# Idle products ahead of the first projection, slot 10 freed by halves, another order of the first pair's chunks, and a last pair written out

## What was changed

1. TensorE multiplies a tile of ones by itself eight times before it waits for the first frames; the result is not used. The last piece of the first projection's loads is split in two.
2. Slot 10 is loaded in two halves: its second half after the fourth of the eight steps of the last part of the output projection, its first half after the last step.
3. The first pair takes its up chunks in the order 0, 1, 4, 5, 2, 3, 6, 7: chunks 0 and 1 hold the first rows of the one half of the columns, 4 and 5 the same rows of the other half. The second half of the gathering and the transposition of the gates come two and three chunks later. The second pair's chunks are loaded in the same order, the first four in two or three pieces.
4. The last pair is written out behind the loop: each of its chunks is a transfer of its own, the last one in four quarters, which now hold the columns' first half in the first two; two of the combinations are put between the third and the last quarter's products, and the third is done by halves behind a copy by halves. The columns of the weights in memory are put in the order that this needs.
5. The separate counters for the later transfers of a pair are replaced by one for the last chunk.

```diff
 
-    HALVED, SINGLES = 3, 10
-    TWO_LOADS = [int(sum(3 if j < HALVED else 2 if j < SINGLES else 1.5 for j in (2 * d, 2 * d + 1))) for d in range(TWOS)]
-
-    FIRST_PIECES = (0, 1, 2, 4, KD)
+
+
+    FIRST_ORDER = (0, 1, 4, 5, 2, 3, 6, 7, 8, 9, 10, 11)
+    SECOND_PIECES = {0: (0, 1, 2, 4), 1: (0, 2, 4), 4: (0, 2, 4), 5: (0, 2, 4)}
+    SINGLES, LATE_SLOT = 10, 10
+    TWO_LOADS = [int(sum(1 + (j == LATE_SLOT) + (len(SECOND_PIECES[j]) - 1 if j in SECOND_PIECES else 1 if j < SINGLES else 0.5)
+                         for j in (2 * d, 2 * d + 1))) for d in range(TWOS)]
+
+    FIRST_PIECES = (0, 1, 2, 4, 6, KD)
     GAIN_COLS = 3 * KD
+    FILLING = 8
 
     with ExitStack() as ctx:
...
@@ -421,8 +428,12 @@
             first_chunk(8)
             sp.wait_ge(slot_used, MIX_CHUNKS - 1)
             first_chunk(9)
-            sp.wait_ge(slot_used, MIX_CHUNKS)
-            first_chunk(10)
+            for i, part in enumerate((slice(SLOT_COLS // 2, SLOT_COLS), slice(0, SLOT_COLS // 2))):
+                if i == 0:
+                    sp.wait_ge(half_used, 1)
+                else:
+                    sp.wait_ge(mixed, 2 * TILES)
+                sp.dma_start(slots[LATE_SLOT][:, part], chunk(LATE_SLOT)[:, part]).then_inc(two_in[LATE_SLOT // 2], 16)
             sp.wait_ge(routed, TILES)
             first_chunk(11)
...
@@ -430,62 +441,54 @@
 
                 sp.wait_ge(slot_used, q * PAIR_CHUNKS + (MIX_CHUNKS - PAIR_CHUNKS + j + 1))
 
-            def credit(d):
-
-
-                for arrived in ((), (), (fifth_in,), (seventh_in,), (ninth_in,), (tenth_half_in, *quarters_in))[d]:
-                    sp.sem_inc(arrived, 16)
-
             def second_pair():
-                for j in range(HALVED):
-                    for i in range(2):
-                        if i == 0:
-                            sp.wait_ge(half_used, j + 1)
+                halves = 1
+                for place, j in enumerate(FIRST_ORDER[:SINGLES]):
+                    pieces = SECOND_PIECES.get(j, (0, 4))
+                    for c0, c1 in zip(pieces, pieces[1:]):
+                        if c1 < 4:
+                            halves += 1
+                            sp.wait_ge(half_used, halves)
                         else:
-                            wait_used(1, j)
-                        part = slice(i * SLOT_COLS // 2, (i + 1) * SLOT_COLS // 2)
+                            wait_used(1, place)
+                        part = slice(c0 * SLOT_COLS // 4, c1 * SLOT_COLS // 4)
                         sp.dma_start(slots[j][:, part], chunk(PAIR_CHUNKS + j)[:, part]).then_inc(two_in[j // 2], 16)
-                for j in range(HALVED, SINGLES):
-                    wait_used(1, j)
-                    sp.dma_start(slots[j], chunk(PAIR_CHUNKS + j)).then_inc(two_in[j // 2], 16)
                 for d in range(SINGLES // 2, TWOS):
                     wait_used(1, 2 * d + 1)
                     sp.dma_start(two_slots[d], two_chunks(TWOS + d)).then_inc(two_in[d], 16)
-                for d in range(TWOS):
-                    credit(d)
+                sp.sem_inc(eleventh_in, 16)
 
             def pair(q, p):
                 for d in range(TWOS):
                     wait_used(q, 2 * d + 1)
                     sp.dma_start(two_slots[d], two_chunks(p * TWOS + d)).then_inc(two_in[d], 16)
-                    credit(d)
+
+                sp.sem_inc(eleventh_in, 16)
 
             def pair_before_last():
                 q = PAIRS - 2
                 for d in range(TWOS - 1):
                     wait_used(q, 2 * d + 1)
                     sp.dma_start(two_slots[d], two_chunks(q * TWOS + d)).then_inc(two_in[d], 16)
-                    credit(d)
-                for j, done in ((PAIR_CHUNKS - 2, two_in[TWOS - 1]), (PAIR_CHUNKS - 1, quarters_in[0])):
+                for j, done in ((PAIR_CHUNKS - 2, two_in[TWOS - 1]), (PAIR_CHUNKS - 1, eleventh_in)):
                     wait_used(q, j)
                     sp.dma_start(slots[j], chunk(q * PAIR_CHUNKS + j)).then_inc(done, 16)
-                for arrived in (tenth_half_in, *quarters_in[1:]):
-                    sp.sem_inc(arrived, 16)
 
             def last_pair():
                 q = PAIRS - 1
-                for d in range(2):
-                    wait_used(q, 2 * d + 1)
-                    sp.dma_start(two_slots[d], two_chunks(q * TWOS + d)).then_inc(two_in[d], 16)
-                for d, arrived in ((2, ((two_in[2],), (fifth_in,))), (3, ((two_in[3],), (seventh_in,))),
-                                   (4, ((two_in[4],), (ninth_in,))), (5, ((two_in[5], tenth_half_in), quarters_in))):
-                    for i in range(2):
-                        wait_used(q, 2 * d + i)
-                        src = chunk(q * PAIR_CHUNKS + 2 * d + i)
-                        size = SLOT_COLS // len(arrived[i])
-                        for k, done in enumerate(arrived[i]):
-                            part = slice(k * size, (k + 1) * size)
-                            sp.dma_start(slots[2 * d + i][:, part], src[:, part]).then_inc(done, 16)
+                for j in range(PAIR_CHUNKS):
+                    wait_used(q, j)
+                    src = chunk(q * PAIR_CHUNKS + j)
+                    if j == PAIR_CHUNKS - 2:
+                        arrived = two_in[j // 2], tenth_half_in
+                    elif j == PAIR_CHUNKS - 1:
+                        arrived = quarters_in
+                    else:
+                        arrived = (odd_in if j % 2 else two_in)[j // 2],
+                    size = SLOT_COLS // len(arrived)
+                    for k, done in enumerate(arrived):
+                        part = slice(k * size, (k + 1) * size)
+                        sp.dma_start(slots[j][:, part], src[:, part]).then_inc(done, 16)
 
...
@@ -709,12 +712,16 @@
                             act.wait_ge(bdown_used, 1)
                     else:
                         act.wait_ge(slot_used, pair_used(q))
-                    nc.scalar.activation(Y[:, n * N:(n + 1) * N], psum[:, DOWN_BANKS[n]], ACT.Copy).then_inc(y_ready, 1)
+                    parts = ((0, N // 2, y_half), (N // 2, N, y_ready)) if last and n == 1 else ((0, N, y_ready),)
+                    for lo, hi, ready in parts:
+                        nc.scalar.activation(Y[:, n * N + lo:n * N + hi], psum[:, DOWN_BANKS[n], lo:hi], ACT.Copy
+                                             ).then_inc(ready, 1)
 
             pair(0)
             pair(1, bdown=True)
-            with act.Fori(2, PAIRS) as q:
+            with act.Fori(2, PAIRS - 1) as q:
                 pair(q)
+            pair(PAIRS - 1, last=True)
             with act.If(overflowing(act)):
                 further_blocks(act, lambda r, p: pair(r + PAIRS))
 
...
@@ -1056,6 +1063,11 @@
                 n = src.shape[0]
                 return pe.transpose(dst, src, ident[0:n, 0:n])
 
+
+
+            pe.wait_ge(ones_ready, 1)
+            for _ in range(FILLING):
+                pe.matmul(psum[:, 4, 0:P], ones, ones, start=True, stop=True)
 
             for i, k in enumerate(reversed(range(KD))):
                 if i in FIRST_PIECES:
...
@@ -1222,6 +1234,8 @@
                         pe.wait_ge(cat_ret, t + 1)
                     mm = pe.matmul(psum[:, MIXED_BANKS[c]], catT[:, k, t * P:(t + 1) * P],
                                    w_out_sb[n][:, k], start=i == 0, stop=i == KD - 1)
+                    if c == 3 and i == KD // 2 - 1:
+                        mm.then_inc(half_used, 1)
                 if i == KD - 1:
                     mm.then_inc(mixed, 1)
 
...
@@ -1371,20 +1384,22 @@
                     mm = turn(psum[:, TURN_BANKS[i], k * P:(k + 1) * P], sig[:, k * P:(k + 1) * P])
                 mm.then_inc(act_turned, 1)
 
-            def wait_chunk(q, j, first):
+            def wait_chunk(q, j, first, last, own):
 
                 if first:
                     if j % 2 == 0:
-                        pe.wait_ge(two_in[j // 2], 32)
-                    return
-                arrived = (*(two_in[j // 2] if j % 2 == 0 else None for j in range(5)), fifth_in, two_in[3], seventh_in,
-                           two_in[4], ninth_in, two_in[5], None)[j]
-                if arrived is not None:
-                    pe.wait_ge(arrived, q * 16 + 16 * (TWO_LOADS[j // 2] - 1 if j % 2 == 0 else 0))
-
-            def pair(q, p, first=False, second=False, own=False):
+                        pe.wait_ge(two_in[j // 2], 48 if j == LATE_SLOT else 32)
+                elif j % 2 == 0:
+                    pe.wait_ge(two_in[j // 2], q * 16 + 16 * (TWO_LOADS[j // 2] - 1))
+                elif last and j < PAIR_CHUNKS - 1:
+                    pe.wait_ge(odd_in[j // 2], 16)
+                elif not last and not own and j == PAIR_CHUNKS - 1:
+                    pe.wait_ge(eleventh_in, q * 16)
+
+            def pair(q, p, first=False, second=False, own=False, last_pair=False):
                 half = UP_CHUNKS // 2
-                for j in range(UP_CHUNKS):
```

(70 more changed lines are left out.)

## The program it belongs to

```python
x = x + jnp.concatenate([o_ret, o_swa, o_mem], axis=-1) @ w_out[l]
x = x + moe_ffn(rms_norm(x, g_ffn[l]), w_router[l], b_router[l], w_up[l], b_up[l], w_down[l], b_down[l])
...
def expert_block(args):
    e, tok, gate = args
    xb = h_pad[tok]
    hu = xb @ w_up[e] + b_up[e]
    x_glu, x_lin = jnp.split(hu, 2, axis=-1)
    x_glu = jnp.minimum(x_glu, SWIGLU_LIMIT)
    x_lin = jnp.clip(x_lin, -SWIGLU_LIMIT, SWIGLU_LIMIT)
    act = x_glu * jax.nn.sigmoid(SWIGLU_ALPHA * x_glu) * (x_lin + 1.0)
    y = act @ w_down[e] + b_down[e]
    return y * gate[:, None].astype(y.dtype)
```

## Where the time went without the edit

| what | value |
|---|---|
| median of 3 executions | 1036.49 us (1036.4 to 1037.47) |
| the profiled execution, its time | 1035.9 us |
| its span | 1033.7 us |
| TensorE busy | 997.6 us (97%) |
| DMA, mean over the span | 411 GB/s, 424.94 MB |
| DMA in the 40 equal slices of the span | 368 400 242 243 368 335 428 433 427 ... 429 268 GB/s |
| TensorE's waits for weights of the experts | 22.5 us in 12 waits of the down products, 3.4 us in 7 of the up products |
| TensorE's wait for the first frames | 4.8 us, once |

### Its profile

How to read it: one execution, slowest core, us unless ns; L and a number is a source line. 1 busy time by engine, 2 the same in 40 slices (tenths; PEclk the granted TensorE clock), 3 DMA queues, 4 the chain that set the end, 5 groups by cost and what they waited for, 6 DMA issues and landing times.

```text
span 1033.7 us, 10934 instructions
## 1 busy us (share of the span) xinstructions
PE 997.6 (97%) x4494; PEld 386.7 (37%) x4494; DVE 202.8 (20%) x486; ACT 114.4 (11%) x230; POOL 12.8 (1%) x26
## 2 busy tenths in 40 slices
PE   8999999999999999999999999899998989999998
PEld 4446553434343434333333334232333324232332
DVE  0456132121111211212121211112111211112012
ACT  2426111010000001010101000000000000000000
POOL 0200000000000000000000000000000000000000
PEclk9999999999999999999999999999999999999999
DMA  9955889999999999999999999999999999999996
GB/s 368 400 242 243 368 335 428 433 427 419 432 429 431 435 431 427 434 435 430 431 435 431 427 434 435 430 430 436 431 427 434 435 430 430 436 430 425 432 429 268
DMA packets 22609, 424.94 MB, mean 411 GB/s; under 512 B 3617, under 2 KB 4385, under 8 KB 6721
## 3 DMA queue, kind: packets, MB, share of 16 engines
q1 hardware_dynamic: 22208, 424.17, 96.4%
q10 hardware_dynamic: 384, 0.54, 0.1%
HBM read 423.65 MB, written 1.05 MB: 411 GB/s over the span
## 4 chain that ended last, share of the span: by engine, by line
PE 70%; DMA 28%; another core or an unknown queue 1%; DVE 0%; issue 0%; ACT 0%; POOLq 0%; SPq 0%; POOL 0%; DVEq 0%
PE psum L1433 31%; DMA everything<-in_w_moe 28%; PE psum L1467 15%; PE psum L1090 4%; PE psum L1314 4%; PE psum L1353 4%; PE psum L1223 3%; PE psum L1057 3%; PE psum L1304 2%; PE psum L1065 2%; PE psum L1082 1%; PE psum L1073 1%; PE psum L1362 0%; DMA everything<-in_x_turned 0%; PE psum L1325 0%
## 5 line engine op out<-in xcount | busy, mean ns | idle before, releaser
L1433 PE MATMUL psum<-everything 128*64 128x512 f32 x2048 | 463.7, 598 | 3.6 <-DMA everything<-in_w_moe 3.4
L1467 PE MATMUL psum<-everything 128*64 128x512 f32 x1024 | 227.8, 595 | 22.5 <-DMA everything<-in_w_moe 22.5
L1433 PEld LDWEIGHTS psum<-everything 128*64 128x64 f32 x2048 | 137.9, 136 | 297.3 <-issue 286.4
L1467 PEld LDWEIGHTS psum<-everything 128*64 128x64 f32 x1024 | 72.2, 137 | 164.9 <-issue 148.9
L736 DVE TENSOR_TENSOR everything<-psum,everything 128x512 f32<-128x512 f32 (+1 forms) x38 | 25.0, 663 | 342.8 <-PE psum L1314 332.5
L1022 DVE TENSOR_SCALAR everything<-psum 128x512 f32<-128x512 f32 x32 | 22.1, 692 | 344.9 <-PE psum L1433 344.9
L1314 PEld LDWEIGHTS psum<-everything 128*128 128x128 f32 x480 | 55.8, 191 | 24.3 <-issue 24.3
L1353 PE MATMUL psum<-everything 128*128 128x512 f32 x128 | 64.2, 606 | 0.0
L693 ACT ACTIVATE everything<-everything 128x512 f32<-128x512 f32 x32 | 20.2, 631 | 390.4 <-DVE everything L1022 390.4
L1314 PE MATMUL psum<-everything 128*128 128x128 f32 x480 | 61.5, 281 | 0.0
L1090 PE MATMUL psum<-everything 128*128 128x512 f32 x96 | 42.1, 594 | 0.0
(11 more groups left out here) (158 smaller groups left out, 296.4 us busy)
## 6 DMA issues: line engine op xcount, KB each, us to landing
everything<-in_w_moe SPq DMA_DIRECT2D x80, 4096.0 KB, 43.0
everything<-in_w_moe SPq DMA_DIRECT2D x27, 2048.0 KB, 15.6
everything<-in_w_moe SPq DMA_DIRECT2D x8, 1024.0 KB, 8.4
everything<-in_w_in SPq DMA_DIRECT2D x3, 2048.0 KB, 26.0
everything<-in_w_out SPq DMA_DIRECT2D x2, 2048.0 KB, 10.1
everything<-in_w_mem_kv SPq DMA_DIRECT2D x1, 2048.0 KB, 17.2
everything<-in_w_moe SPq DMA_DIRECT2D x4, 512.0 KB, 36.5
everything<-in_w_in SPq DMA_DIRECT2D x1, 1024.0 KB, 8.3
```

What stands on the lines that cost most here:

```text
L1433: mm = pe.matmul(psum[r:r + SLOTS, bank], XT[:, k, r:r + SLOTS], weights[i][:, column:column + N], start=k == 0 and not first, stop=k == K ...
L1467: mm = pe.matmul(psum[r:r + SLOTS, DOWN_BANKS[n]], actT[:, 2 * i + k, r:r + SLOTS], slot[:, column:column + N], start=i == 0 and k == 0, s ...
```

## Measured

About level: a run takes 0.29% less time than it did.

The changed kernel takes 1033.80 us (median of 10 executions, 1032.54 to 1035.58) where the kernel before takes 1037.14 us (median of 10). The ratio is 0.9971 with a 95% interval of 0.9961 to 0.9981, so by this ratio it is faster by 3.0 us (2.0 to 4.0 us; the two medians lie 3.3 us apart), not by the 5.7 us forecast, and it lies above the range.

A forecast was written before the change was run, and what follows sets the result against it. The prediction took TensorE to bound the opening and the weight transfers to bound the experts' stage from about 136 us. Its terms, 1.7 + 2.2 + 1.8 = 5.7 us, gave 1030.8 us, range 1028.8 to 1033.0 us.

The forecast's parts named there:

- the opening: TensorE before 136 us: full pace from the first true product, 1.7 us earlier, with no other wait to swallow it.
- the middle: Hole in the transfers, 126.5 to 134.6 us: slot 10 freed by halves starts chunk 11 3.2 us earlier; net 2.2 us.
- the end: Behind the last transfer: with single chunks TensorE waits for the last quarter; about 1027.2 us for 1029.0 us, 1.8 us.
- the first give-back: Behind the hole: the next pair's first pieces wait for TensorE again and give back about 1 us.
- The strongest way to a slower kernel: Transfers run ahead, second pair's finer pieces leave holes, written-out last pair stalls on new code: 1039.0 us; slower 0.04.

## Review

### Why the prediction was wrong

The prediction was right in direction and wrong in size: 5.7 us were forecast, 3.0 us were measured. It summed three parts: the opening (idle products, so that TensorE's first products run at full pace), the middle (a slot loaded by halves, which fills a hole in the transfers) and the end (the last pair written out). Each was then timed alone on the kernel before: the opening brought 1.7 us (1.7 forecast), the middle 0.7 us (2.2 forecast), the end 1.0 us (1.8 forecast), each give or take about 1 us; together 3.4 us, which agrees with the whole. The main cause of the outcome is that the bytes brought forward in the middle are for the most part given back, while the opening's gain comes through in full. The end falls short by less, and what it brings has another reason than the forecast one.

**The opening was forecast to bring 1.7 us, with the full pace from the first true product: timed alone the size held, the place only in part.** In the kernel before, TensorE's first true products ran at half pace until 8.3 us, and the chain from there to the first pair has hardly a wait that is not TensorE's own work (0.3 us and 0.2 us on VectorE). With eight idle products ahead of them and nothing else of the change but one more piece of loads, TensorE began the first pair at 137.93 us instead of 139.41 us and the kernel took 0.9984 of the time before (0.9975 to 0.9993). Taken out of the whole change, the idle products cost 0.9 us.

How many true products are still slow differs: in six traces with idle products the loads reach their full pace between 5.4 and 7.3 us, and the first pair begins between 137.93 and 138.89 us. In the profiled execution of the whole change 0.94 us showed: there the first true weight loads were still a slow pace apart. The Trainium skill says, in "TensorE: Matmul & The Clock Gate", section "What's actually happening", that TensorE's default state is throttled and that activity releases it. The traces agree: the record of the granted clock begins, at the 2.4 GHz level, at 8.16 us in the kernel before, where TensorE had been at work since 4.84 us, and at 5.98 us in the changed kernel, where it had been at work since 0.98 us; the first loads at full pace follow at 8.29 and 6.37 us. Ahead of its first entry this record is empty, and there the windows print 1.00 although the loads come 0.86 us apart instead of 0.43 us.

**The middle was forecast to bring 3.2 us into the hole and to give back 1 us: the net of 2.2 us failed.** What was brought in and the first give-back were right. With the middle alone the transfers moved 326 instead of 254 GB/s from 120 to 140 us, 1.44 MB or 3.3 us at 431 GB/s, and lost 25 GB/s from 140 to 160 us, 0.5 MB or 1.2 us. What was left out is the second give-back: from 200 to 220 us another 16 GB/s were lost, 0.3 MB or 0.7 us. With the whole change it was 42 GB/s, 0.84 MB or 1.9 us, and in two more traces with the same opening and middle 18 and 5 GB/s.

There the first 4 MB transfers wait until both their slots are free, and the ring has no more room than TensorE gives it: TensorE is busy without a break up to and beyond that point. A transfer that runs further ahead only waits longer there. Loading the third pair's first chunks singly took that dip away (428 instead of 352 GB/s from 208 to 216 us). In the end the middle alone was worth 0.7 us (ratio 0.9993, 0.9984 to 1.0002), so the forecast 2.2 us lies outside; and loading slot 10 whole in the changed kernel cost 0.1 us. By bytes the trace of the middle alone would leave some 1.4 us (3.3 - 1.2 - 0.7). Beyond what TensorE's own start explains, the lead in bytes at 260 us was 0.1 MB in the profiled execution of the whole change and 0.5 to 0.65 MB (1.1 to 1.5 us) in four other traces with this middle. Between that and the timed 0.7 us the runs don't decide.

**The end was forecast to bring 1.8 us by an earlier last addition, because TensorE was thought late by some 2 us: that step failed, and the gain came from elsewhere.** The prediction took the windows' last bytes (1022.3 us) for the arrival of the last quarter. In the kernel before, the last load of weights was issued at 991.6 us and landed 32.0 us later, at 1023.57 us (the shortest of the 12 loads behind the last pair's two double ones):

```profile
L488 SPq DMA_DIRECT2D everything<-in_w_moe x12: 327/862/8461, 940.1 to 991.6; - x12
...
DMA to landing us min/median/max: 32.0/49.1/50.7
```

TensorE began that quarter's products at 1024.36 us, so it was late by 0.8 us. That the double transfer of the first two chunks made it late was read rightly: TensorE waited 1.88 us for it at the start of the last pair, and with single chunks it doesn't wait there. In the changed kernel it has caught up and idles for 0.15 us until the last quarter is there (1023.89 us). But the two combinations of 1.99 us, put between that wait and the last products, use up what was won: from the landing of the last quarter to the start of the last addition it takes 5.5 us in both kernels (1023.57 to 1029.06 us before, 1023.84 to 1029.39 us now), where the forecast had 4.9 us behind its earlier arrival. The last addition comes 0.33 us later instead of 1.8 us earlier.

What the end did bring, 1.0 us alone (ratio 0.9990, 0.9981 to 0.9999), lies behind the last addition, a term that the prediction left out: from that addition's end to the end of the span it takes 2.5 us instead of 4.0 us. From the landing of the last weights to the end of the span it takes 10.2 to 10.4 us in the five kernels that store their four results in a row, and 8.7 to 9.0 us in the five with the new end, in which 2.6 us lie between the second and the third. With the two combinations moved behind the products, the last addition started at 1027.09 us, 5.2 us behind the landing, and yet it took 10.3 us from the landing to the end; the kernel's median was 1034.79 us, 1.0 us above that of the changed kernel, with overlapping intervals. In all five kernels with the stores in a row, one of the 16 parts of the last store lands 1.5 to 1.8 us behind the others, just after a load of instructions of 16 KB; in the five others that load falls ahead of the last store's packets. That this load is what delays the store is read from the times of ten traces; it was not tested by itself. That the end's size came near the forecast is luck.

**The strongest way to a slower kernel, the finer pieces leaving holes and the written-out code stalling TensorE,** did come in its first half (the dip at 140 to 152 us, 371 instead of 416 GB/s), but only as a give-back. Of the second half nothing shows: TensorE runs from 960 to 1000 us without idle time in the changed kernel.

### What to carry to other kernels

Bytes brought forward are a gain only as far as the ring's slots are: while another engine frees the slots and is itself never idle, ask of each transfer behind the hole which slot it waits for, up to the point where that engine begins to wait for data, and sum the give-backs. A gain on that engine's own chain comes through whole. At the end of a kernel, count from the landing of the last load, and not from its last bytes, to the landing of the last store, and not to the last operation; and look at what else the DMA queues carry while the last store is on its way.

### What was not expected of the hardware

- Four stores of 256 KB each in a row left SyncE waiting for their end 3.2 to 3.7 us in five kernels; with 2.6 us between the second and the third addition behind which they are issued it waited 1.7 us in five others. In each of the first five a packet of 16 KB of the instruction queue began 1.1 to 1.4 us after the issue of the last store, took 0.9 to 1.1 us, and one of the store's 16 parts landed 1.5 to 1.8 us after the other 15. In the others such a packet ended at the latest 0.3 us after that issue, the next one began no earlier than 0.03 us before the store's last landing, and the 16 parts landed within 0.25 us. What sets the time of these loads is not known.
- The Trainium skill says, in "DMA: Bandwidth & Descriptors", section "Anatomy of one DMA — SWDGE (gpsimd) path", and so of another path than that of SyncE's stores here, that the semaphore can't be updated until the last byte is confirmed in the target memory. The traces agree that a wait stands behind the last bytes: the last landing comes 0.4 to 0.5 us after the end of the last store's last packet, both where the store was late (1032.87 and 1033.33 us in the kernel before) and where it wasn't (1031.80 and 1032.18 us in the changed kernel).
- The last transfers thin out before they end: 266, 180, 41 and 8 GB/s in the four microseconds from 1020 us on in the changed kernel, and the last quarter lands at 1023.84 us, between 3 and 4 us after the rate began to fall.
- TensorE's start of the first pair differs between executions with the same opening, because the number of slow loads does: with the idle products it came between 137.93 and 138.89 us in six traces, without them between 139.41 and 140.23 us in four.
